# Attention units of a hybrid trunk: weights transposed three units behind the scores and values taken four behind, in place of two and three

## What was changed

In pass n of its loop PE took the scores of unit n, transposed the weights of unit n-2 and multiplied the values of unit n-3. Now it transposes unit n-3 and takes the values of unit n-4. ACT copies the turned weights of unit n-3 behind the exponents of unit n, where it copied those of unit n-2, and DVE copies the result of unit n-4 in place of n-3. Each loop has one pass more. The number of buffers and every wait stay as they are: DVE still waits for `Tn["PT", n - 3]` before it writes the scaled scores of unit n.

```diff
-                for n in range(len(UNITS) + 3):
+                for n in range(len(UNITS) + 4):
                     if n == 4:
                         pe.wait_ge(vector_done, Vc["rope", 4])
                         pe.wait_ge(scalar_done, Sc["kcT"])
                     if 2 <= n < len(UNITS):
                         scores(n)
-                    if 2 <= n < len(UNITS) + 2:
-                        turn_probs(n - 2)
-                    if n >= 3:
-                        values(n - 3)
+                    if 3 <= n < len(UNITS) + 3:
+                        turn_probs(n - 3)
+                    if n >= 4:
+                        values(n - 4)
...
-                for n in range(2, len(UNITS) + 3):
+                for n in range(2, len(UNITS) + 4):
                     if n < len(UNITS):
                         softmax_max(n)
                     if n <= len(UNITS):
                         softmax_scale(n - 1)
-                    if n >= 3:
-                        attended(n - 3)
+                    if n >= 4:
+                        attended(n - 4)
...
-                for n in range(1, len(UNITS) + 2):
+                for n in range(1, len(UNITS) + 3):
                     if n < len(UNITS):
                         exps(n)
-                    if n >= 2:
-                        probs_turned(n - 2)
+                    if n >= 3:
+                        probs_turned(n - 3)
```

## What the kernel has to compute

```python
def attend(q, k, v, mask, sink):
    s = jnp.einsum('bqkgd,bskd->bkgqs', q.astype(F32), k.astype(F32)) * (HEAD_DIM ** -0.5)
    if mask is not None:
        s = jnp.where(mask, s, -jnp.inf)
    sk = sink.astype(F32)[None, :, :, None, None]
    m = jnp.maximum(jnp.max(s, axis=-1, keepdims=True), sk)
    e = jnp.exp(s - m)
    prob = e / (jnp.sum(e, axis=-1, keepdims=True) + jnp.exp(sk - m))
    o = jnp.einsum('bkgqs,bskd->bqkgd', prob, v.astype(F32))
    return o.astype(q.dtype)
```

## The kernel as it stood

| | |
|---|---|
| time, median of 3 runs | 2640.79 us (2637.38 to 2641.95) |
| the profiled execution: its time, its span | 2636.77 us, 2635.0 us |
| PE, matmul: busy | 2562.1 us (97%) |
| PE, weight load: busy | 2305.2 us (87%) |
| DVE busy | 1207.5 us (46%) |
| ACT busy | 818.4 us (31%) |
| POOL busy | 240.8 us (9%) |
| mean granted TensorE clock | 0.990 |

### Profiler output for the unedited kernel

How to read it: one execution, slowest core, us unless ns; L and a number is a source line. 1 busy time by engine, 2 the same in 40 slices (tenths; PEclk the granted TensorE clock), 3 DMA queues, 4 the chain that set the end, 5 groups by cost and what they waited for, 6 DMA issues and landing times. The chain is left out here.

```text
span 2635.0 us, 39254 instructions
## 1 busy us (share of the span) xinstructions
PE 2562.1 (97%) x17187; PEld 2305.2 (87%) x17187; DVE 1207.5 (46%) x1797; ACT 818.4 (31%) x1216; POOL 240.8 (9%) x190
## 2 busy tenths in 40 slices
PE   6999999999999999999999999999999999999998
PEld 5949757799998999999987677678999989999997
DVE  3688657622234322323367868664222352222225
ACT  5432222622235422121364321244222362221122
POOL 0031312001111000000001302210011200000000
PEclk9999999999999999999999999999999999999999
DMA  7332111033332232323214221011332312222221
GB/s 251 120 93 80 33 34 67 24 114 121 120 97 97 80 100 93 101 92 100 80 52 139 93 64 33 19 67 57 120 120 81 112 65 65 80 69 92 65 81 41
DMA packets 215201, 224.68 MB, mean 85 GB/s; under 512 B 29544, under 2 KB 205104, under 8 KB 214134
## 3 DMA queue, kind: packets, MB, share of 16 engines
q1 hardware_dynamic: 215030, 222.17, 26.3%
HBM read 213.49 MB, written 8.65 MB: 84 GB/s over the span
## 5 line engine op out<-in xcount | busy, mean ns | idle before, releaser
L664 PE MATMUL ps<-arena_parts,weights_parts 128*128 128x320 f32 x8768 | 1512.6, 310 | 2.3 <-DVE arena L1525 1.5
L664 PEld LDWEIGHTS ps<-arena_parts,weights_parts 128*128 128x128 f32 x8768 | 1339.5, 188 | 28.0 <-DVE modulation L1426 6.6
L544 DVE TENSOR_TENSOR weights_parts<-weights,weights_parts 128x2048 fp32r<-128x2048 f32 (+2 forms) x134 | 269.9, 2014 | 766.6 <-ACT weights_parts L536 766.4
L664 PE MATMUL ps<-normed_parts,weights_parts 128*128 128x320 f32 x2528 | 575.5, 309 | 0.0
L664 PEld LDWEIGHTS ps<-normed_parts,weights_parts 128*128 128x128 f32 x2528 | 424.6, 188 | 0.0
L536 ACT CAST weights_parts<-weights 128x2048 fp32r<-128x2048 f32 (+2 forms) x134 | 224.3, 1674 | 260.3 <-PE ps L664 146.1
L635 PE MATMUL ps<-arena_parts,weights_parts 128*128 128x320 f32 x768 | 123.2, 315 | 1.9 <-DVE arena_parts L1907 1.9
L2375 POOL TENSOR_TENSOR normed<-normed 128x320 f32<-128x320 f32 (+1 forms) x24 | 28.9, 1203 | 1037.3 <-ACT normed L2286 973.2
L635 PEld LDWEIGHTS ps<-arena_parts,weights_parts 128*128 128x128 f32 x768 | 114.7, 188 | 6.4 <-DVE arena_parts L1907 2.9
L1920 DVE TENSOR_TENSOR act<-arena,ps 128x640 f32<-128x640 f32 x40 | 32.8, 821 | 171.7 <-PE ps L664 171.7
L1188 PE MATMUL ps<-arena,residual 128*128 128x512 f32 x256 | 111.2, 592 | 0.0
(11 more groups left out here) (281 smaller groups left out, 2655.4 us busy)
## 6 DMA issues: line engine op xcount, KB each, us to landing
weights<-in_w_in_dram SPq DMA_DIRECT2D x48, 1024.0 KB, 5.3
weights<-in_ada_w_dram SPq DMA_DIRECT2D x40, 1024.0 KB, 6.0
weights<-in_ffn_w_gate_dram SPq DMA_DIRECT2D x22, 1024.0 KB, 5.2
weights<-in_ffn_w_up_dram SPq DMA_DIRECT2D x22, 1024.0 KB, 5.3
weights<-in_ffn_w_down_dram SPq DMA_DIRECT2D x24, 768.0 KB, 5.0
weights<-in_w_out_dram SPq DMA_DIRECT2D x8, 1024.0 KB, 5.3
residual_dram<-residual SPq DMA_DIRECT2D x2, 2560.0 KB, 12.8
residual<-residual_dram SPq DMA_DIRECT2D x2, 2560.0 KB, 9.9
```

Source lines behind the costliest of these rows:

```text
L544: Vc(dve.tensor_tensor(part_view(m, 1), raw_view(n), part_view(m, 0).bitcast(F32), ALU.subtract) .then_inc(vector_done, 1), "part", m)
L664: m = pe.matmul(tokens(s)[0:cols, lo:hi], a[:, k, oc], x[k][:, lo:hi], start=k == 0 and i == 0, stop=k == n - 1 and i == 2)
```

## A guess before measuring

The prediction took a two-pass chain through all engines, with PE nearly full, as the bound. Per layer 4.4 + 2.0 - 1.2 = 5.2 us, 10.4 us for two layers, gave 2651 us, range 2645 to 2656.

## On the chip

Change in run time: +0.46%.

| | before | after |
|---|---|---|
| time, median of 5 runs each | 2638.88 us (2637.38 to 2641.95) | 2651.61 us (2648.40 to 2653.99) |
| ratio, 95% interval | | 1.0046 (1.0031 to 1.0060) |
| span of the profiled execution | 2635.0 us | 2649.8 us |
| PE, matmul: busy | 2562.1 us | 2559.8 us |
| first scores (L1274) to gates, first layer | 443.66 to 501.90: 58.24 us | 442.86 to 509.18: 66.32 us |

The change made the kernel slower by 12.7 us. PE's busy time fell by 2.3 us while the profiled span grew by 14.8: the new time is idle, not work.

A forecast was written before the change was run, and what follows sets the result against it.

The forecast's parts named there:

- The length of the chain: Attention loop, all engines: two passes grow from 6.3 us by the transposes' 1.1 to 7.4, or 0.54 us a unit.
- The sum over passes: PE's added waits in each layer's loop: 8 x 0.54 = 4.4 us plus 5 x 0.41 = 2.0 us.
- The head start: Loop's start: scores run ahead of the first transposes, which had waited up to 1.5 us; PE gains 1.2 us a layer.
- That nothing behind absorbs it: After the attention loop PE goes straight on to the gates and is the limit there, so the loss stays whole.
- The way to the other side: Maximum's wait ends before PE needs anything behind it; PE's 4.2 us of waits vanish in both layers: 2632.4 us.

## Afterwards

### Why the prediction was right

**The main cause.** With three score buffers, DVE may write unit n's scaled scores only after PE has transposed unit n-3. The change put these transposes right behind the scores of unit n, so the maximum, released by the scores 1.20 us after they began, came 2.31 us after. Behind the maximum, ACT does the exponents and only then the copy that the older values need, and PE waits for that copy. This path closes on itself every two passes: it took 6.26 us and now takes 7.36, while PE's own work for two passes is about 6.24 (with the copy put first, a pass took 3.12 us). The cause was tested from three sides. With a fourth score buffer and nothing else undone the kernel took 2634.98 us; with the old order and only the wait moved behind the transposes of its own pass, 2655.69 us; with the wait kept but ACT's copy put ahead of the exponents, 2629.78 us. The kernel before took 2639 us and the changed one 2651.61 us. PE's idle time in the two loops grew by 14.9 us.

**The time.** I forecast 2651 us in a range of 2645 to 2656, and slower with 0.85; it was 2651.61. As a difference I had 10.4 us, and it was 12.7 (95% interval 8.2 to 15.8) against a kernel before that took 2638.88 us in these runs, 1.9 us less than the 2640.79 I started from. That the forecast lies within 1 us is luck in part. The 10.4 us was a forecast of waits, and PE's idle time in the loops grew by 14.9; PE was also 2.3 us less busy in them, since less of them ran at the lower clock, which I had not reckoned with. At the same mean granted clock, 0.992, one execution of either kernel took 2634.68 and 2649.43 us, 14.8 us apart.

**The length of the chain.** I read it from five starts in the rows as 6.3 us per two passes and added the transposes' 1.1 to get 7.4. The trace shows 7.36. This step held, because a chain of starts holds its gaps and hand-overs in it, where a sum of busy times would not.

**The sum over passes.** I had eight units of a layer wait for eight transposes and five for six, 6.4 us. This step held. From the first values of 384 keys to the gates, PE's waits were 1.7 us before and 8.0 after in the first layer, 1.4 and 7.9 in the second: 6.3 and 6.5 us more. Against the kernel with a fourth buffer, whose first loop also ran some 7 us at the lower clock and whose second kept the full clock as well, the changed kernel's loops are 66.32 - 59.14 = 7.2 and 64.37 - 57.10 = 7.3 us longer, so the price by this measure is somewhat above 6.4.

**The head start.** This was the term that I had wrong. I took off 1.2 us a layer, because scores run ahead of the first transposes, which had waited. That wait went, but others came in its place. The first line here is from the kernel before, the others from the changed one:

```profile
448.45 0.44 PE L1325 MATMUL ps<-const,arena 128*128 128x128 f32 x2 [1.49 <-DVE arena L1816]
```

```profile
447.06 0.49 PE L1274 MATMUL ps<-arena 64*128 64x128 f32 x4 [0.89 <-DVE arena L1805]
...
450.49 0.44 PE L1337 MATMUL ps<-arena 128*64 128x128 f32 x4 [1.17 <-ACT arena L2180]
...
452.68 0.70 PE L1337 MATMUL ps<-arena 128*64 128x128 f32 x4 [0.52 <-ACT arena L2180]
```

Over the units of 128 keys PE waited 1.49 + 0.28 + 0.65 = 2.4 us in the first layer before, and 0.89 + 1.17 + 0.52 = 2.6 after, the 0.89 ahead of the fourth unit's scores. In the second layer it was 1.8 before and 3.5 after. So nothing was gained, and this is why PE's idle time grew by more than I forecast: 6.3 + 0.2 and 6.5 + 1.7 us are 14.7 of the 14.9. With a fourth buffer the same 0.90, 1.17 and 0.52 us stand in the first layer: they don't come from the score buffers. With ACT's copy ahead of the exponents the values don't wait at all. That the kernel with a fourth buffer was 0.16% faster than before (0.03% to 0.29%) is therefore no head start that remains: PE was idle for 8.9 us in its two loops and for 7.9 before, but busy for 107.3 us and 110.2 before, less of it at the lower clock. At a mean granted clock of 0.992 four executions of it took 2634.19 to 2635.22 us, and the one of the kernel before 2634.68. Whether the later weights help PE to keep its clock, or these executions happened to, is not shown.

**That nothing behind absorbs it.** From the scores of unit 12 to the gates it was 28.85 us in both layers before, and 36.00 and 35.99 after. About 2.1 us of this is one more unit's transposes and values, which the change moves behind that point; the other 5 us are waits. Behind the second loop the rest took 834.6 us before and 834.2 after, so next to nothing of it was given back. This step held.

**The way to the other side.** I named a case in which the maximum's wait ends before PE needs anything behind it, at 2632 us. The kernel as changed is not that case: its values wait 9.7 us in the first loop. With ACT's copy ahead of the exponents, what PE needs no longer stands behind the maximum's wait, and the kernel took 2629.78 us.

The Trainium skill, page "Perfetto Trace Analysis", section "Optimization Strategy", says of consistent bubbles, the same gap repeating on the engine that should be saturated, that they "can mean there isn't enough SBUF/PSUM for the next tile to be allocated". The trace agrees: the gap of 1.05 to 1.27 us before every second group of values fell to 0.2 us or less between units of 512 keys with one buffer more. But it went too with the same buffers and another order on ACT, so such a gap names a loop of waits, of which the buffer is one link.

### What to carry to other kernels

When an engine's list is re-ordered so that work is taken later, look for every wait that frees a buffer by that work: its distance shrinks by as much, and a wait that lay a pass back may now stand behind work of its own pass. A deeper pipeline needs a buffer more for what it holds longer, or an order in which the late hand-over doesn't stand behind the new wait. And follow the chain once around until it closes: if a round is as long as the busiest engine's own work, every microsecond put into it counts, though the profile shows that engine at 97%. A wait that goes at the start of a loop is a gain only if the same engine doesn't wait as long a few steps on: follow the start, too, through all engines.

### What the runs showed of the hardware

PE's granted clock fell to half in some of these loops and not in others. Here is the view by stretches (stretch, its length, PE busy, granted clock, DMA share, GB/s): first the kernel before in its second layer, then the changed kernel in its second layer and, in two stretches, in its first.

```profile
1746.40:1757.00 10.60, 10.49 (x54) 0.52 0.66 231
```

```profile
1755.00:1767.00 12.00, 8.82 (x74) 1.00 0.77 285
...
449.00:452.60 3.60, 1.99 (x16) 1.00 0.93 347
452.60:459.60 7.00, 6.92 (x36) 0.51 0.51 167
```

0.51 and 0.52 are the lower of the two levels, 1.2 GHz of 2.4. In the first layer of the changed kernel the fall came behind a stretch in which PE was busy for 1.99 of 3.60 us; in the second layer PE was busy for 8.82 of 12.00 us, waited as long before the same values, and the clock held. Over the same 3.60 us of the second loop (1757.38 to 1760.98) PE was busy for 1.99 us as well, at a granted clock of 1.00. The two layers of that kernel differ by 66.32 - 64.37 = 1.95 us from first scores to gates, the first with 7 us at the lower level. This is part of why runs of one kernel lie 5 us and more apart here: the kernel before took 2649.09 us at a mean granted clock of 0.984 and 2634.68 at 0.992. And it is why a difference of one layer's loop is better read where both runs kept the full clock.

The Trainium skill, page "TensorE: Matmul & The Clock Gate", section "What's actually happening", says that a gate passes half or all of the pulses, by how busy PE has been of late. The trace agrees with the two levels. Which of these loops falls the trace does not settle: the same waits, 1.17 and 0.52 us, were followed by a fall in one layer and not in the other.
